# Two transformer blocks on one core: the order of the three rounded products in the feature and down products

**Trace summary.** One profiled execution on the slowest core, in us unless ns is written; L12 is line 12 of the kernel. 1 busy time (PEld: TensorE's weight loads), 2 busy tenths in 40 slices (PEclk: granted clock), 3 DMA queues, 4 the chain that ended last, 5 costly groups with the idle time before them and its releaser, 6 DMA issues.

```text
span 2207.5 us, 30651 instructions
## 1 busy us (share of the span) xinstructions
PE 2125.9 (96%) x11803; PEld 1808.6 (82%) x11803; DVE 1729.4 (78%) x1691; ACT 1346.7 (61%) x1445; POOL 106.5 (5%) x138
## 2 busy tenths in 40 slices
PE   7999999999999999999999999999999999999995
PEld 6977897789888695998897788888888888888884
DVE  7567668777765665677889898988988888988996
ACT  4754446555434423443683678777777777777874
POOL 2000000000010010101000000000000000000000
PEclk9999999999999999999999999999999999999998
DMA  8854654557876312777765899999999999999994
GB/s 320 287 190 172 220 191 158 181 210 260 293 267 253 117 52 77 274 251 295 244 229 193 295 378 379 375 380 387 367 396 363 393 365 390 363 388 382 376 377 170
DMA packets 249520, 621.27 MB, mean 281 GB/s; under 512 B 13722, under 2 KB 22293, under 8 KB 249366
## 3 DMA queue, kind: packets, MB, share of 16 engines
q1 hardware_dynamic: 229524, 530.29, 65.3%
q0 software_dynamic: 16864, 81.86, 10.4%
q10 hardware_dynamic: 3042, 7.87, 0.9%
HBM read 611.60 MB, written 12.58 MB: 283 GB/s over the span
## 4 chain that ended last, share of the span: by engine, by line
PE 83%; DVE 11%; ACT 2%; DMA 2%; issue 1%; POOL 0%; POOLq 0%; DVEq 0%; ACTq 0%
PE ps L1589 28%; PE ps L724 14%; PE ps L1594 14%; PE ps L770 8%; PE ps L751 5%; DVE ring_low L2360 3%; DVE ada L2369 3%; PE ps L826 2%; DVE arena L2369 2%; DVE arena L2360 1%; PE ps L1560 1%; ACT arena L1635 1%; PE ps L1378 1%; ACT part_high L1638 1%; PE ps L1301 1%
## 5 line engine op out<-in xcount | busy, mean ns | idle before, releaser
L3375 DVE TENSOR_TENSOR w_low<-ring,w_high 128x2048 fp32r<-128x2048 f32 x288 | 655.3, 2287 | 87.4 <-PE ps L1594 66.7
L2325 ACT CAST w_high<-ring 128x2048 fp32r<-128x2048 f32 x288 | 550.5, 1915 | 174.4 <-PE ps L1594 155.7
L1638 ACT CAST part_high<-ring 128x1024 fp32r<-128x1024 f32 x287 | 296.6, 1048 | 279.2 <-PE ps L724 113.0
L1589 PE MATMUL ps<-w_high,tokens_hl 128*128 128x512 f32 x1792 | 448.1, 392 | 3.6 <-ACT w_high L2325 3.6
L2360 DVE TENSOR_TENSOR ring_low<-ring,part_high 128x1024 fp32r<-128x1024 f32 x287 | 341.0, 1217 | 135.7 <-ACT part_high L1638 133.6
L1589 PEld LDWEIGHTS ps<-w_high,tokens_hl 128*128 128x128 f32 x1792 | 333.7, 188 | 71.9 <-ACT w_high L2325 3.8
L1594 PE MATMUL ps<-w_low,tokens_hl 128*128 128x512 f32 x896 | 241.0, 391 | 0.5 <-DVE w_low L3375 0.5
L770 PE MATMUL ps<-part_high,arena_split 128*128 128x512 f32 x752 | 233.8, 392 | 6.9 <-issue 4.5
L1589 PE MATMUL ps<-w_high,hidden_hl 128*128 128x512 f32 x896 | 224.0, 392 | 0.0
L1594 PEld LDWEIGHTS ps<-w_low,tokens_hl 128*128 128x128 f32 x896 | 168.6, 188 | 36.9 <-DVE w_low L3375 1.2
L1589 PEld LDWEIGHTS ps<-w_high,hidden_hl 128*128 128x128 f32 x896 | 166.4, 188 | 33.6
(11 more groups left out here) (303 smaller groups left out, 2425.1 us busy)
## 6 DMA issues: line engine op xcount, KB each, us to landing
ring<-in_moe_w_gate SPq DMA_DIRECT2D x96, 1024.0 KB, 7.2
ring<-in_moe_w_up SPq DMA_DIRECT2D x96, 1024.0 KB, 7.3
ring<-in_moe_w_down SPq DMA_DIRECT2D x96, 1024.0 KB, 7.1
slab<-in_ada_w POOLq DMA_DIRECT2D x64, 768.0 KB, 5.2
ring<-in_w_in SPq DMA_DIRECT2D x19, 2048.0 KB, 7.6
ring<-in_w_ff SPq DMA_DIRECT2D x16, 2048.0 KB, 8.8
hT<-in_moe_w_up SPq DMA_DIRECT2D x16, 1024.0 KB, 7.2
hT<-in_moe_w_gate SPq DMA_DIRECT2D x16, 1024.0 KB, 7.5
```

Source lines behind the costliest of these rows:

```text
L1589: pe.matmul(ps[:, bank, :], acts[:, x_, k0 + k, :], high[:, k, h * 512:(h + 1) * 512], start=(start and k + x_ == 0), stop=False)
L1638: L(nc.scalar.copy(o, i), s)
L2325: nc.scalar.copy(high, whole).then_inc(sem("high_ready"), 1)
L3375: V.tensor_tensor(low, whole, high.bitcast(F32), ALU.subtract).then_inc(sem("low_ready"), 1)
```

**Starting point.**

| | before |
|---|---|
| median of 3 runs | 2212.25 us |
| the profiled execution's own time | not recorded apart; the three runs took 2207.32, 2212.25 and 2216.94 us |
| its span | 2207.5 us |
| PE busy | 2125.9 us, 96% |
| PE weight load (PEld) busy | 1808.6 us, 82% |
| VectorE, ScalarE busy | 1729.4 us (78%), 1346.7 us (61%) |
| matmuls, weight loads | 11803, 11803 |
| feature products L724 | 3 x 1120, 14% of the chain that ended last |
| down products L770 | 752 + 376, 8% of the chain |
| experts' products L1589, L1594 | 28% and 14% of the chain |

**Task.**

```python
# first block
z, xbc, dt_raw, q, k, v, u, gates = split(h @ w_in)
x = x + g1 * ((g_ssd * y_ssd + g_attn * y_attn + g_pool * y_pool) @ w_out)
h = _rms(x, norm2_w) * (1 + sc2) + sh2
x = x + g2 * (square(relu(h @ w_ff1)) @ w_ff2)
# second block, layer 0, then layer 1
x = x + g1 * mixer_ab(hn, ...);  x = x + g2 * ((silu(hn @ wg) * (hn @ wu)) @ wd)
x = x + g1 * mixer_cd(hn, ...);  x = x + g2 * moe_swiglu(hn, ...)   # 8 experts, not touched
```

**Patch.**

`feature_chunk` now does, for each tile and k, both products with the high weights one after the other, and then, in a second pass, those with the low weights; its waits for the high and low activations stand together ahead of the part. `down_parts` calls a new `both_terms`, which goes over the activations' part, then the weights' part, then h, so that the four products with the high token tile stand together and then the two with the low one. The last two k of a down product keep the old `terms`.

```diff
--- before.py
+++ after.py
@@ -712,20 +712,25 @@
 
                 for q, k0, k1, w_, last in parts_of(name, c):
                     tiles = w_[0].shape[2] // P
-                    for x_, y_ in TERMS:
-                        if y_:
-                            pe.wait_ge(sem("low_part"), q + 1)
-                        if first_of is not None and (x_, y_) != (0, 1):
-                            done = 4 * SPLIT_UNITS.index(first_of) + (at + k1 + 1) // 2
-                            pe.wait_ge(sem("h_low" if x_ else "h_high"), done)
-                        for j in range(tiles):
-                            for k in range(k0, k1):
-                                end = complete and last and (y_, k) == (1, k1 - 1) and (j % 2 == 1 or j == tiles - 1)
+                    if first_of is not None:
+                        done = 4 * SPLIT_UNITS.index(first_of) + (at + k1 + 1) // 2
+                        pe.wait_ge(sem("h_high"), done)
+                        pe.wait_ge(sem("h_low"), done)
+                    for j in range(tiles):
+                        for k in range(k0, k1):
+                            for x_ in range(2):
                                 mm = pe.matmul(ps[:, bank + j // 2, (j % 2) * S:(j % 2 + 1) * S],
-                                               w_[y_][:, k - k0, j * P:(j + 1) * P], h_split[x_][:, at + k, :],
-                                               start=(x_ + y_ + at + k + j % 2 == 0), stop=end)
-                                if end:
-                                    mm.then_inc(lin_done, 1)
+                                               w_[0][:, k - k0, j * P:(j + 1) * P], h_split[x_][:, at + k, :],
+                                               start=(x_ + at + k + j % 2 == 0), stop=False)
+                    pe.wait_ge(sem("low_part"), q + 1)
+                    for j in range(tiles):
+                        for k in range(k0, k1):
+                            end = complete and last and k == k1 - 1 and (j % 2 == 1 or j == tiles - 1)
+                            mm = pe.matmul(ps[:, bank + j // 2, (j % 2) * S:(j % 2 + 1) * S],
+                                           w_[1][:, k - k0, j * P:(j + 1) * P], h_split[0][:, at + k, :],
+                                           start=False, stop=end)
+                            if end:
+                                mm.then_inc(lin_done, 1)
                     if not last:
                         mm.then_inc(sem("part_done"), 1)
                         if between:
@@ -771,6 +776,16 @@
                                        w_[y_][:, 0, h * 512:(h + 1) * 512], start=(begin and j == 0), stop=(end and j == 2))
                     return mm
 
+                def both_terms(w_, k, t, begin):
+
+                    for x_ in range(2):
+                        for y_ in range(2 - x_):
+                            for h in range(2):
+                                mm = pe.matmul(ps[:, 4 + 2 * t + h, :], lhs(x_, k)[:, t * P:(t + 1) * P],
+                                               w_[y_][:, 0, h * 512:(h + 1) * 512], start=(begin and x_ + y_ == 0),
+                                               stop=False)
+                    return mm
+
                 for c in range(n_chunks):
                     kept = []
                     size = plan.chunks[plan.stage[name][0] + c][1]
@@ -779,8 +794,7 @@
                             for k, (q, _, _, w_, last) in enumerate(parts_of(name, 0)):
                                 pe.wait_ge(sem("low_part"), q + 1)
                                 by_token(t, k)
-                                for h in range(2):
-                                    mm = terms(w_, k, t, h, k == 0, False)
+                                mm = both_terms(w_, k, t, k == 0)
                                 if t:
                                     mm.then_inc(lin_done if last else sem("part_done"), 1)
                         n = size
@@ -794,8 +808,7 @@
                         ready(n)
                         if c < n_chunks - 1 or k0 < size - 2:
                             for t in range(TT):
-                                for h in range(2):
-                                    mm = terms(w_, n, t, h, n == 0, False)
+                                mm = both_terms(w_, n, t, n == 0)
                             if last:
                                 mm.then_inc(lin_done, 2 if name == "cd_out" else 1)
                             else:
```

**Effect.** The kernel needs nearly the same time, 0.47% more.

The changed kernel takes 2221.72 us (median of 6 runs, 2220.37 to 2223.61) beside 2211.35 us of the kernel before (6 runs, 2207.32 to 2216.94): a ratio of 1.0047, 95% interval 1.0035 to 1.0059. It was run a second time, on another occasion, and gave 1.0038 (1.0022 to 1.0054). The second set (7 runs, median 2219.08 us) stood beside 18 runs of the kernel before (2212.86 us). So it is slower by 10.4 us at the median in the first set and by 6.2 us in the second: within the forecast range (2206 to 2222), but more than the 2.8 us that the sum held.

A forecast was written before the change was run, and what follows sets the result against it. TensorE was taken to bound both changed places, so only time per product or a new wait could count: 2212.25 us, plus 0 for repeated tiles, plus 2.8 for four waits, gave 2215 us, between 2206 and 2222.

The forecast's parts named there:

- the sum: Whole kernel: 2212.25 us before, plus 0 from repeated tiles, plus 2.8 from later low halves, or 2215 us.
- Repeated tiles gain nothing: Feature and down products: a repeated stationary tile saves no time, gain 0; were 13.5 ns saved each, 22 us back.
- Changing the bank at each product: Down products: if each bank change doubled the fixed 13.5 ns, 960 would cost 13 us; slower by over 0.5%: chance 0.06.
- The later low half costs 0.7 us at each of four stages, 2.8 us: First part of four stages: products wait for the low activations, 0.7 us later in ff1, four times 2.8 us.
- the half per cent: Whole kernel: the outcome that its time stays within 0.5% of the kernel before, chance 0.87.

**Why the prediction was right in range, and too small in its sum.**

**Main cause.** The slowdown (1.0047, interval 1.0035 to 1.0059) comes from the wait for the low half of the activations, which the change moved ahead of the first product of four stages. With the kernel before and only that wait moved, the ratio was 1.0036 (1.0025 to 1.0046). With the whole change but the first chunk of those stages left as before, it was 1.0001 (0.9990 to 1.0012). The order of the products has no part in it that these runs can show. The wait costs its own length at each stage, and more is then lost to the lower clock over an execution: 29.5 us with that wait alone moved, 24.6 in the kernel before beside it.

**"Repeated tiles gain nothing": right.** The forecast took this from the old trace, where low-to-high steps with and without a repeat were equally long, 0.22 us. After the change the stationary tiles are still loaded once for each matmul, 11803 of both, and a stretch of 240 down products takes 54.45 us in both kernels. The 768 feature products of ff1 took 92.38 us before, and 92.40 us with 672 of them in the new order and the first chunk left as before. With the down products alone changed the ratio was 0.9989 (0.9976 to 1.0001). The Trainium skill ("TensorE: Matmul & The Clock Gate", "Step-by-step: what each phase is for") says that the load is an instruction of its own, so that one load can serve many matmuls. Here each matmul came with its own load, as the counts show, so sharing in the program's text was not sharing on the engine.

**"Changing the bank at each product" as the way to a slower end (2228 us): wrong as a mechanism.** The stretch of 54.45 us, unchanged, and the ratio 0.9989 with the down products alone speak against any such cost.

**"The later low half costs 0.7 us at each of four stages, 2.8 us": right in kind, slightly small.** Measured along the chain it is 0.84 us in ff1, the first feed-forward product (3.80 us from the norm's reciprocal to the first product before, 4.64 after); the missing 0.14 us is the time from the end of VectorE's instruction to the first matmul. The same distance grew by 0.84 us in the gated unit and by 0.85 us in the cd stage, and q begins 0.84 us later (29.65 before, 30.49 after). The forecast also had later parts find their low half ready. But q splits its activations in two halves, and the first product of the second half waited another 0.37 us. That makes about 3.7 us together.

**The step that failed: the sum ended with the wait.** It held no term for what the wait does to TensorE's clock. The idle time ahead of the first product of ff1, the gated unit and cd grew from 1.7 to 2.5 us. At the entry of ff1 the clock was then at 1.2 GHz for part of the stretch: a mean of 0.83 over the 10 us around the first product in the changed kernel, when it was run again, and with the wait alone moved. It was 1.00 there in the kernel before, with the first chunks as before, with the down products alone changed, and with the idle time filled by one or by two matmuls. At the lower clock the first 24 products of ff1 took 4.54 us instead of 2.88. Over whole executions the changed kernel lost 31.1 us to the lower clock in its first 6 runs and 27.6 in 7 later ones, the kernel before 24.4 to 24.6: 3 to 6.5 us more. With the 3.7 us of waits that gives some 7 to 10 us, and the medians differ by 10.4 and 6.2 us. The Trainium skill ("TensorE: Matmul & The Clock Gate", "What's actually happening") has the clock gated to half by default and released by activity. These traces agree in so far as, at the entries of ff1, the gated unit and cd, it fell only at entries with the longer idle time, 5 of 9, and stayed at 1.00 at the 6 where that time was filled.

**The number was also lucky.** The measured median lies 0.3 us below the upper end of the forecast range, 2222 us, and no term of the sum led there; the ratio of 1.0047 lies just inside the half per cent that the forecast gave a chance of 0.87.

**What stays open.** Three traces have the longer idle time of 2.5 us unfilled. All three have the drop of the clock at the entry of ff1, two have it at cd, and none at the gated unit, though the engine idled as long there and ran matmuls of the same forms just before. The five traces with 1.7 us, or with the idle time filled, have it at none of their 15 entries of these stages. So the longer idle time makes the drop possible but does not decide it, and what does is not shown. An estimate: if each of the five drops costs the 1.66 us measured in ff1, that is about 2.8 us for each of the three executions. That is most of the smaller measured loss of 3.2 us and less than half of the larger one of 6.5. Other half-clock stretches wander: over 671 to 691 us, far from any moved wait, the mean clock is 0.83 in the changed kernel, 1.00 in the kernel before, and 0.91 with the first chunks as before. In its profiled execution the changed kernel had 20.5 us more at half clock than the kernel before had in its own, ahead of the stretch that ends each of them; only some 6.8 us of them stand at the entries of ff1 and cd. Why the others grew isn't settled.

**What to carry to other kernels.**

Before you reorder products to share an operand, see whether the profile counts fewer loads than matmuls anywhere; where it counts as many, as here, expect little from sharing, and look at the waits that have to move with the order. A wait that is moved ahead of a stage's first product costs its own length and, if TensorE already idles there, perhaps a fall of the clock: price both. Where a new order needs an operand earlier, leave the chunk in which that operand is still being made in the old order; with that the ratio was 1.0001 here.

**What the runs showed of the hardware that was not expected.**

- Adding work made the kernel no slower: with one constant matmul (0.76 us in ff1) in each of four waits the ratio was 1.0019, without it 1.0038, and the time lost to the lower clock was 22.9 and 27.6 us. The intervals of the two ratios overlap. With two (1.39 us) little was lost as well (25.5 us), but the filler was longer than the wait, and the ratio was 1.0037.
- An idle time of 1.7 us ahead of the first product of ff1, the gated unit or cd left the clock at 1.00 in every trace. With one of 2.5 us a stretch at 1.2 GHz stood at the entry of ff1 in three traces of three, at cd in two, at the gated unit in none. At ff1 the 0.84 us between them cost another 1.66 us (4.54 - 2.88) in the first 24 products.
- Executions of one and the same kernel spread by 0.5%: of the kernel before, 32 runs from 2208.53 to 2219.91 us, with mean clocks from 0.986 up; a difference of 4 us is only seen in a comparison of many runs.
